# Set-up loads rearranged, and more fills run among the column sums of a stick-breaking attention block

## What was changed

The rows of x for blocks 0 to 5 are all issued at the start, without waits between them, the first four on semaphores of their own. `W1` is loaded after blocks 0 and 1 have landed, in eight groups of 256 columns over all 1024 rows, instead of two halves of 1024 columns in sixteen loads of 128 rows; a matmul group waits only for its own columns. The loads of the spatial weights, mask and small constants wait for the sixth of these groups. The casts of later weights begin with block 8 instead of block 4. At a "c" tick TensorE may go through further fills where VectorE alone has to empty the banks, and VectorE runs those of its own fills that lie in that reach at the same tick, after the running product (`dve_pr`) and ahead of `dve_x` and `dve_y`.

```diff
--- before.py
+++ after.py
@@ -142,15 +142,16 @@
         return [sem("%s_%d" % (name, i)) for i in range(n)]
 
 
-    d_cst, d_g1, d_fg, d_lg, d_bs, d_ws, d_mk, d_w1a, d_w1b, d_wc = (
+    d_cst, d_g1, d_fg, d_lg, d_bs, d_ws, d_mk, d_wc = (
         sem("d_cst"), sem("d_g1"), sem("d_fg"), sem("d_lg"), sem("d_bs"), sem("d_ws"), sem("d_mk"),
-        sem("d_w1a"), sem("d_w1b"), sem("d_wc"))
+        sem("d_wc"))
+    d_w1 = sems("d_w1", 8)
     v_cst, g_nh, g_tiny, g_wsb, t_rsum, v_negb = (
         sem("v_cst"), sem("g_nh"), sem("g_tiny"), sem("g_wsb"), sem("t_rsum"), sem("v_negb"))
 
     t_f, a_f, v_f = sem("t_f"), sem("a_f"), sem("v_f")
 
-    d_x1 = sems("d_x1", 2)
+    d_x0, d_x1 = sems("d_x0", 4), sems("d_x1", 2)
     a_ss, v_ts, g_rs, v_hb, a_zs = sem("a_ss"), sem("v_ts"), sem("g_rs"), sem("v_hb"), sem("a_zs")
     d_hTs, d_qs, d_zas, d_dvs = sems("d_hTs", 2), sems("d_qs", 4), sems("d_zas", 4), sems("d_dvs", 2)
 
@@ -389,19 +390,40 @@
             while self.due is not None and self.due[0] <= cols:
                 self.due = next(self.gen, None)
 
-        def ahead(self, cols):
-            while self.due is not None and self.due[1] <= cols:
+        def among_sums(self, cols):
+
+            last = reach(cols)
+            while self.due is not None and (self.due[0] <= cols or (self.due[1] is not None and self.due[1] < last)):
                 self.due = next(self.gen, None)
 
     def at(cols):
-        return cols, cols
+        return cols, None
+
+    def strict(x):
+
+        return x[0] in ("T", "dv", "vl", "s") or (x[2] == 0 and x[0] in ("mm", "v", "pa", "pb", "o"))
+
+    def dve_alone(x, cols):
+
+        if x[0] in ("pa", "pb"):
+            return x[2] > 0 and END[NO["g" + x[0][1], x[1], x[2]]] <= cols
+        return x[0] == "gb" or (x[0] == "ga" and x[2] > 1)
+
+    REACH = {}
+
+    def reach(cols):
+
+        if cols not in REACH:
+            r = r0 = len([c for c in END if c <= cols])
+            while r < NO["pa", NT - 1, 0] and (START[r] <= cols or (not strict(FILLS[r]) and all(
+                    dve_alone(FILLS[f], cols) and not by_act(*FILLS[r - 3]) for f in range(r0, r - 2)))):
+                r += 1
+            REACH[cols] = r
+        return REACH[cols]
 
     def pe_due(x, part=0):
-
         r = NO[x]
-        start = START[r] + (END[r] - START[r]) * part // 2
-        waits = x[0] in ("T", "dv", "vl", "s") or (x[2] == 0 and x[0] in ("mm", "v", "pa", "pb", "o"))
-        return start, start if waits or r < 3 or r >= NO["pa", NT - 1, 0] else END[r - 3]
+        return START[r] + (END[r] - START[r]) * part // 2, r
 
     def behind(x, n):
 
@@ -414,21 +436,17 @@
 
 
     def sp_setup(e):
-        for blk in range(4):
-            e.dma_start(out=x0[blk], in_=x_d[blk * 128:(blk + 1) * 128, :]).then_inc(d_x1[blk % 2], 16)
-            if blk == 0:
-                e.dma_start(out=c32, in_=cst_d).then_inc(d_cst, 16)
-                e.dma_start(out=g1, in_=g1_d).then_inc(d_g1, 16)
-            if blk % 2 == 1:
-                e.wait_ge(d_x1[0], 16 * (blk // 2 + 1))
-                e.wait_ge(d_x1[1], 16 * (blk // 2 + 1))
-        e.wait_ge(d_w1a, 16 * 8)
+        sp_x1(e, 0)
+        e.dma_start(out=c32, in_=cst_d).then_inc(d_cst, 16)
+        sp_x1(e, 1)
+        e.dma_start(out=g1, in_=g1_d).then_inc(d_g1, 16)
+        for blk in range(2, 6):
+            sp_x1(e, blk)
+        e.wait_ge(d_w1[7], 16)
         e.dma_start(out=ws32, in_=wsT_d).then_inc(d_ws, 16)
         e.dma_start(out=mk32, in_=msk_d).then_inc(d_mk, 16)
         e.dma_start(out=lgb, in_=lg_d).then_inc(d_lg, 16)
         e.dma_start(out=bsv, in_=bsT_d).then_inc(d_bs, 16)
-        sp_x1(e, 4)
-        sp_x1(e, 5)
         e.dma_start(out=fg, in_=fg_d).then_inc(d_fg, 16)
 
     def x1buf(blk):
@@ -438,7 +456,10 @@
     def sp_x1(e, blk):
         if blk >= 6:
             e.wait_ge(v_hb, blk - 1)
-        e.dma_start(out=x1buf(blk), in_=x_d[blk * 128:(blk + 1) * 128, :]).then_inc(d_x1[blk % 2], 16)
+        e.dma_start(out=x1buf(blk), in_=x_d[blk * 128:(blk + 1) * 128, :]).then_inc(x1_landed(blk)[0], 16)
+
+    def x1_landed(blk):
+        return (d_x0[blk], 16) if blk < 4 else (d_x1[blk % 2], 16 * (blk // 2 - 1))
 
     def sp_fill(e):
         for kind, a, m in A_ORDER:
@@ -623,10 +644,9 @@
                 t = a
                 yield pe_due(x)
                 ps = bank_free(e, *x)
-                if t == 0 and m == 0:
-                    e.wait_ge(d_w1a, 16 * 8)
-                if t == 0 and m == 8:
-                    e.wait_ge(d_w1b, 16 * 8)
+                if t == 0 and m % 2 == 0 and m <= 12:
+                    for j in ((m // 2,) if m < 8 else (m // 2 + 2,) if m < 12 else (4, 5)):
+                        e.wait_ge(d_w1[j], 16)
                 if m == 0:
                     emptied(e, "T", 4 * t + 2, 0)
                     emptied(e, "T", 4 * t + 3, 0)
@@ -783,7 +803,7 @@
                     pe_z(e, x)
                     along.to(pace(r + 1))
                 else:
-                    along.ahead(pace(r))
+                    along.among_sums(pace(r))
                     pe_c(e, x)
         along.to(TOTAL)
 
@@ -793,7 +813,7 @@
             kind, a, m = x
             if kind == "rms":
                 yield at(START[NO["mm", a // 4 - 1, 4 * (a % 4)]] if a >= 4 else 0)
-                e.wait_ge(d_x1[a % 2], 16 * (a // 2 + 1))
+                e.wait_ge(*x1_landed(a))
                 if a >= 2:
                     filled(e, "T", a - 2, 0)
                 e.activation(out=hb1[a % 2], in_=x1buf(a), func=AF.Square, accum_out=c_ss(a)).then_inc(a_ss, 1)
@@ -1015,7 +1035,7 @@
                 e.tensor_copy(out=vl[:, 4 * a:4 * a + 4], in_=bank(*x)[:, 0:4]).then_inc(v_f, 1)
         for x in B_ORDER:
             kind, t, m = x
-            yield at(due_of(x))
+            yield due_of(x), (NO[x] if dve_alone(x, START[NO[x]]) else None)
             if kind == "v":
                 dve_in(e, t, m, x)
                 if m > 0:
@@ -1214,11 +1234,15 @@
         dve_negb(e)
         for r in range(LAST_TICK):
             along.to(pace(r))
+            if r < NTK and ENT[r][0] == "c":
+                if ENT[r - 1][0] == "z":
+                    dve_pr(e, ENT[r - 1][1])
+                along.among_sums(pace(r))
             for g in X_AT.get(r, []):
                 dve_x(e, g)
             for ch in Y_AT.get(r, []):
                 dve_y(e, ch)
-            if 0 < r <= NTK and ENT[r - 1][0] == "z":
+            if 0 < r < NTK and ENT[r - 1][0] == "z" and ENT[r][0] == "z":
                 dve_pr(e, ENT[r - 1][1])
         along.to(TOTAL + 2)
 
@@ -1240,12 +1264,13 @@
     NWC = len(WC)
 
     def pool_main(e):
-        for c in range(8):
-            e.dma_start(out=W1[:, c, 0:1024], in_=win_d[c * 128:(c + 1) * 128, 0:1024]).then_inc(d_w1a, 16)
-        for c in range(8):
-            e.dma_start(out=W1[:, c, 1024:2048], in_=win_d[c * 128:(c + 1) * 128, 1024:2048]).then_inc(d_w1b, 16)
         e.memset(tiny, 2.0 ** -25).then_inc(g_tiny, 1)
         e.memset(nh, -0.5).then_inc(g_nh, 1)
+        for blk in range(2):
+            e.wait_ge(d_x0[blk], 16)
+        for j in (0, 1, 2, 3, 6, 7, 4, 5):
+            e.dma_start(out=W1[:, :, 256 * j:256 * (j + 1)],
+                        in_=win_d[:, 256 * j:256 * (j + 1)].rearrange("(c p) n -> p c n", p=128)).then_inc(d_w1[j], 16)
         e.wait_ge(g_nh, 1)
         for blk in range(4):
             pool_rs(e, blk)
@@ -1255,7 +1280,7 @@
         n = 0
         for blk in range(4, NB):
             pool_rs(e, blk)
-            while n < NWC * (blk - 3) // (NB - 4):
+            while n < NWC * (blk - 7) // (NB - 8):
                 pool_wc(e, n)
                 n += 1
         for t in range(NT):
```

## What the kernel has to compute

```python
def rmsnorm(x, g):
    xf = x.astype(jnp.float32)
    y = xf * lax.rsqrt(jnp.mean(xf * xf, axis=-1, keepdims=True) + EPS)
    return (y * g.astype(jnp.float32)).astype(x.dtype)
...
        h = rmsnorm(x, norm_g[l])
        proj = jnp.einsum('bsd,de->bse', h, w_in[l])            # w_in: 1024 x 5632
        q, k, v, z_a, u_b, v_b, z_b, g_a, g_b = jnp.split(proj, pts, axis=-1)
        y_a = stick_breaking_attention(q, k, v) * jax.nn.silu(z_a)      # 8 heads x 64
        y_b = spatial_gating(gelu(u_b), gelu(v_b), ...) * jax.nn.silu(z_b)
        p_a = jnp.einsum('bse,ed->bsd', y_a, w_up_a[l])
        p_b = jnp.einsum('bse,ed->bsd', y_b, w_up_b[l])
        merged = jax.nn.sigmoid(g_a) * p_a + jax.nn.sigmoid(g_b) * p_b
        x = x + jnp.einsum('bsd,de->bse', merged, w_out[l])
    return rmsnorm(x, final_norm_g)

# attention, for each block of queries, with s < t only:
#   w[t,s] = sigmoid(z[t,s]) * exp(sum over s < j < t of log_sigmoid(-z[t,j])),   out = w @ v
```

## The kernel as it stood

| | us |
|---|---|
| time before, median of three (1911.67 to 1927.36) | 1912.19 |
| profiled execution, its own time | 1910.51 |
| its span (slowest core; the cores: 1893.2 to 1909.0) | 1909.0 |
| TensorE matmul busy | 1535.2 (80%) |
| VectorE busy | 1231.6 (65%) |
| ScalarE busy | 1168.5 (61%) |
| GpSimd busy | 179.8 (9%) |
| TensorE's granted clock, slowest core | 0.903 of full |

### Its profile

How to read it: one execution, slowest core, us unless ns; L and a number is a source line. 1 busy time by engine, 2 the same in 40 slices (tenths; PEclk the granted TensorE clock), 3 DMA queues, 4 the chain that set the end, 5 groups by cost and what they waited for, 6 DMA issues and landing times.

```text
span 1909.0 us, 26282 instructions; the slowest of 8 cores (1893.2 to 1909.0 us)
## 1 busy us (share of the span) xinstructions
PE 1535.2 (80%) x7287; PEld 572.1 (30%) x7287; DVE 1231.6 (65%) x1617; ACT 1168.5 (61%) x1439; POOL 179.8 (9%) x172
## 2 busy tenths in 40 slices
PE   2679878889767788888879877887987887888676
PEld 1234323333222222232323322332332332333222
DVE  1334546666465955876786677588578768866944
ACT  1236657778577565866766576585667557666621
POOL 3111111101000100200110010011002001001100
PEclk9889889989888889898989898998999899899878
DMA  9987656654413323343423343343343233334213
GB/s 219 167 122 142 110 126 89 129 109 65 105 49 125 108 83 115 118 149 124 150 92 108 133 130 110 124 153 102 108 161 126 86 117 133 122 108 174 92 64 132
DMA packets 116876, 228.01 MB, mean 119 GB/s; under 512 B 49920, under 2 KB 80128, under 8 KB 109568
## 3 DMA queue, kind: packets, MB, share of 16 engines
q1 hardware_dynamic: 79536, 193.83, 32.4%
q0 software_dynamic: 37200, 32.51, 10.9%
HBM read 200.09 MB, written 53.48 MB: 133 GB/s over the span
## 4 chain that ended last, share of the span: by engine, by line
PE 55%; ACT 13%; issue 12%; DVE 11%; DMA 7%; DVEq 1%; ACTq 0%; POOL 0%; SPq 0%; POOLq 0%
PE ps L683 12%; PE ps L638 8%; PE lp L737 8%; PE ps L769 6%; PE ps L700 6%; PE ps L710 5%; PE lp L741 3%; ACT ring L912 3%; DMA dv_s<-U 3%; ACT X L928 2%; DVE ring L1191 2%; ACT L L922 2%; PE ps L641 2%; DMA U<-x 2%; PE ps L670 2%
## 5 line engine op out<-in xcount | busy, mean ns | idle before, releaser
L912 ACT ACTIVATE ring<-lp 128x1024 f16<-128x1024 f32 x576 | 586.6, 1029 | 465.7 <-PE lp L737 317.3
L1191 DVE TENSOR_TENSOR ring<-ring 128x1024 f16<-128x1024 f16 x500 | 343.9, 688 | 152.6 <-ACT ring L912 146.1
L1199 DVE TENSOR_TENSOR ring<-ring,X 128x4096 f16<-128x4096 f16 x144 | 329.1, 2287 | 144.9 <-ACT X L928 144.8
L737 PE MATMUL lp<-q,kT 64*128 64x512 bf16 x1152 | 260.6, 446 | 104.2 <-ACT ring L912 61.3
L683 PE MATMUL ps<-U 128*128 128x512 bf16 x1024 | 267.0, 403 | 20.0 <-DVE U L1048 8.3
L638 PE MATMUL ps<-U 128*128 128x512 bf16 x768 | 195.9, 399 | 19.6 <-DVE U L1102 9.4
L737 PEld LDWEIGHTS lp<-q,kT 64*128 64x128 bf16 x1152 | 81.2, 132 | 354.7 <-issue 353.7
L769 PE MATMUL ps<-ring,dvb 128*64 128x512 f16 x1152 | 175.2, 431 | 13.1 <-DVE ring L1199 12.9
L710 PE MATMUL ps<-U 128*128 128x512 bf16 x512 | 129.7, 398 | 28.7 <-DVE U L1170 28.7
L676 PE MATMUL ps<-U 128*128 128x512 bf16 x512 | 135.9, 409 | 20.4 <-DVE U L1048 18.6
L700 PE MATMUL ps<-U 128*128 128x512 bf16 x512 | 136.6, 403 | 8.7 <-DMA U<-y_s 6.4
(11 more groups left out here) (83 smaller groups left out, 1552.4 us busy)
## 6 DMA issues: line engine op xcount, KB each, us to landing
U<-w_s SPq DMA_DIRECT2D x64, 768.0 KB, 4.6
U<-w_s SPq DMA_DIRECT2D x40, 1024.0 KB, 6.9
U<-x SPq DMA_DIRECT2D x60, 512.0 KB, 8.3
out<-U POOLq DMA_DIRECT2D x32, 512.0 KB, 3.2
hT_s<-U SPq DMA_DIRECT2D x8, 1024.0 KB, 6.4
U<-hT_s SPq DMA_DIRECT2D x8, 1024.0 KB, 9.1
dvb<-dv_s SPq DMA_DIRECT2D x20, 256.0 KB, 4.8
dvb<-dv_s SPq DMA_DIRECT2D x36, 128.0 KB, 4.2
```

What stands on the lines that cost most here:

```text
L737: ins = e.matmul(ps[:, hh * 512:(hh + 1) * 512], lhsT=kT[HP[hh], p, base + i:base + 128 * G:G], rhs=qb[ch % 4][HP[hh], :], start=True, sto ...
L912: e.activation(out=ring[:, k % NRING, :], in_=ZP[TICK["z", k] % 2], func=AF.Sigmoid, scale=-0.125).then_inc(a_sig, 1)
L1191: e.tensor_tensor(out=ring[:, k % NRING, :], in0=ring[:, (k - 1) % NRING, :], in1=ring[:, k % NRING, :], op=ALU.mult).then_inc(v_pr, 1)
L1199: e.tensor_tensor(out=ring[:, k:k + 4, :], in0=ring[:, k:k + 4, :], in1=Xb[s % 4].unsqueeze(1).to_broadcast([128, 4, 1024]), op=ALU.mult). ...
```

## Measured

Run time went down by 1.4%.

The changed kernel took 1886.11 us (median; 1884.14 to 1888.68). Against the kernel before, run beside it, the ratio is 0.9855 with a 95% interval of 0.9821 to 0.9888: faster by 1.45%, some 26 us under the 1912.19 us of the first table. Executions that one die made clearly longer, at a lower granted clock, are left out of every ratio here.

What follows compares the result with a forecast made beforehand. TensorE was taken as the busiest engine, waiting mostly for DMA where the change acts. From 1912 us, 9 for the set-up and 3 for the sums were subtracted, giving 1900 us, expected range 1884 to 1914.

Steps and rivals of the forecast that it cites:

- Within 1%: Whole kernel: the case of a time within 1% of the kernel before, given chance 0.64.
- the last term of the sum: Column sums: TensorE's longer reach acts only just after a pa or pb fill, in some fifth of sums; 3 us gained.
- a risk, of delayed products: Column sums: VectorE, waiting in order for further matmuls, delays its X products by 0.3 us at each of 76 sums.
- The set-up term: Before the first scores: 18 us gained from removed casts, minus 9 us for the later mask; 9 us net gain.
- The delay of the mask: Set-up: mask load waits for the sixth weight group, moving block 4's transposition to 61 us; 9 us lost.
- the 18 us: Set-up: about 18 of 23 us of small-transfer waits (store freeing ScalarE's buffer, first q load) vanish without casts until block 8.
- The way to the other side: Set-up and sums: slow column-group pieces plus delayed X products add 19 + 23 us, giving 1942 us.
- its first premise: Set-up weight loads: 512-byte pieces of the column groups go so slowly that the sixth group lands at 65 us.

Runs made afterwards that it cites:

- The set-up part alone: The changed kernel with TensorE's reach and VectorE's order at the sums put back, keeping the new loads and casts: 1909.05 us, ratio 0.9947 to the kernel before.

## Review

### Why the prediction had the direction and not the size

The forecast was 1900 us, a gain of 12, in a range of 1884 to 1914; the kernel took 1886.11, a gain of 26. The direction was right and the time is inside the range, near its lower end. "Within 1%" was thought likeliest, and it came out 1.45% faster.

**The main cause of the measured gain** (some 22 of the 26 us) is the order of VectorE's list at three column sums, those just ahead of the output matmuls of tiles 0, 2 and 5. There TensorE had finished the last branch projections, and VectorE was free, but its list had the product with the exponential next. It waited for ScalarE, did that product (2.29 us), and only then emptied the banks and added, while TensorE stood still for 4.9, 5.2 and 4.8 us. With VectorE alone reordered at these three sums, and every other engine as before, the kernel took 0.9906 of its time (0.9876 to 0.9937), and the mean span of the cores fell from 1902.4 to 1878.1 us, as with the whole change (1878.0). With the running product moved alone the ratio was 1.0000.

The Trainium skill, page "PSUM — Partial Sum Buffer", section "Engine vs sequencer instructions", says that the queues of ScalarE, VectorE and GpSimd are strict first-in, first-out. The trace agrees: the emptying that was ready at 1061.2 us began at 1066.46, behind the X product.

**The step that failed** is the last term of the sum, 3 us for the part at the sums. I priced only TensorE's wait for the logarithm (12.9 us in 950) and the few sums at which it may run further. That wait fell little: ahead of all the sums TensorE stood 42.0 us, 47.5 before, and 12.4 in the stretch that I had priced. VectorE's new order appeared in the forecast only as a risk, of delayed products. The profile of before had the line to read: 28.7 us of TensorE idle ahead of the output matmuls, ended by VectorE's addition. It is now 13.3. The term should have been about 22 us: the three stretches shortened by 8.7, 7.9 and 5.3 us. That the measured time still lies inside the range is in part luck: this term was 19 us too small, the other one, below, 4 to 9 too large, and the width of the range took up the rest.

Each stretch gave 5 us by the wait itself (idle time fell by 4.8, 5.2 and 5.1 us). The rest came with the clock. Behind the 5.2 us wait the granted clock was 0.61 for 7 busy us and eight matmuls took 3.57 us; without the wait it stayed at 1.00 and they took 1.90. The time at half clock fell by 8.2, 10.3 and 2.5 us in the three stretches, so the clock added 3.9, 2.7 and 0.2 us.

The Trainium skill, page "TensorE: Matmul & The Clock Gate", section "What's actually happening", says that half rate is the default and that activity releases it. The rows of this place agree: 1.00 while TensorE worked, 0.60 over the wait, 0.61 over the 7 us behind it, then 1.00.

**The set-up term** was 9 us: 18 for small transfers freed from casts, minus 9 for a mask that lands later. The delay of the mask was as told and milder: block 4's transposition began at 57.2 us, where I had 61, because the sixth weight group had landed by 40.4 us and not 46. Of the 18 us, 12.0 came: the wait behind the store was gone from the set-up. The wait for the first q load did not go, it grew from 11.4 to 16.7 us. A cast of 1 MB was issued at 86.7 us, with block 8, just ahead of that load; so was a store of 1 MB, at 85.4 us, as in the kernel before, and how much of the wait is the cast's is not shown. The first score came 6.4 us earlier, averaged over the cores.

What I left out is what the moved casts do behind the first score. The first 24 units of attention took 104.7 us, 94.6 before: ScalarE waited there for 10.4 us for a store that met the casts, and TensorE for 6.7 us for ScalarE. With the casts put back at block 4 they took 93.4, but the first score came at 115.8 us instead of 105.9. So the casts only moved their cost across the first score. The set-up part alone timed at 0.9947 (0.9922 to 0.9973) of the kernel before, but seven of the ten executions of the kernel before in that ratio ran with a core at a granted clock under 0.9, and none of the part alone did. Against the other three it gained about 2 us on the slowest core and 5 us by the mean of the cores, and its trace shows none. So the term of 9 us was worth 0 to 5; where these lie is open.

**The way to the other side**, weights in slow pieces and late X products, did not come about, though its first premise holds in part. With pieces of 512 bytes the weights were written at 115 GB/s, with 2048 bytes at 149 before. The forecast had priced them at 111 GB/s, an average over all software DMA of the first 150 us and not the rate of these loads (149), so it was near by luck. VectorE's X products were not held up: its idle time ahead of them fell from 144.9 to 94.7 us.

TensorE's longer reach brought nothing that shows. With it cut to the old one, VectorE's new order and the old set-up, the ratio was 0.9822 (0.9762 to 0.9882). Whether leaving it out is better was not settled.

### What to carry to other kernels

Where an engine's list puts an instruction that waits for a long chain (logarithm, sum, exponential) ahead of one that is ready, look at who waits for the ready one: the busiest engine may stand still while the one with that list is idle too. Read it from the idle time ahead of the next stage's first matmuls and its releaser, then from both engines' timelines at that place, and price reorderings of every engine by that line, not only by the wait that the change is about. A transfer moved off one critical load has to be followed to the next: here the casts cost about 10 us on either side of the first score. And before a ratio is split into shares, compare the granted clocks of the executions on both sides of it.

### What the runs showed of the hardware

A wait of TensorE of about 5 us cost up to 8.7 us of the stretch, because its clock fell from 2.4 to 1.2 GHz in it; at the place shown it came back only 5.6 us after the work had begun again. Casting weight loads were written at 149 GB/s on 16 engines in pieces of 2048 bytes and at 115 in pieces of 512, each beside other loads. In one execution all four cores of a die were granted 0.81 of the clock from 130 to 210 us, while they were as busy as the others. Four matmuls of that stretch took 1.22 us there, against 1.03 of a pass at full clock, and these cores lost 12 us.
